# Gate products of the recurrent mixer moved to the state section of the round before, and level products on all 64 columns

### What does this kernel compute?

```python
def rwkv7_group(p, ...):
    r, k, v, xw, xa, xg = split_cols(p, RWKV_SPLITS)      # after mixing with the token before
    w = -softplus(-(w0 + tanh(xw) @ w_decay_up)) - 0.5
    decay = exp(-exp(w))
    a = sigmoid(a0 + xa @ a_up)
    g = sigmoid(xg) @ g_up                                # the gate: 160 -> 1024
    kk = k * k_k / norm(k * k_k)
    k = k * (1.0 + (a - 1.0) * k_a)
    def step(state, inp):
        sa = einsum('bhvk,bhk->bhv', state, -kk_t)
        state = state * w_t + sa * (kk_t * a_t) + v_t * k_t
        return state, einsum('bhvk,bhk->bhv', state, r_t)
    _, y = scan(step, s0, ...)
    yn = layer_norm_per_head(y) * lnx_w + lnx_b
    bonus = sum(r * k * r_k) * v
    return (yn + bonus) * g
```

### What was edited?

The gate products of round i + 1 (two accumulating pairs of matmuls, 256 columns each, one pair a lane) leave the gap after `product(2)`. Each pair now follows its lane's first state product in round i, and their target moves from PSUM bank 4g + 2 to 4g. ScalarE's copy of the result moves from the sigmoids to behind `applied`, and the output products wait for it. Separately, `first`, `product` and `doubled` now stream all 64 columns of each block instead of every needed 32, and the copies pick the needed half from PSUM.

```diff
--- before.py
+++ after.py
@@ -182,8 +182,8 @@
 
 
     PD = steps("prep_d", "km kv kk cs k2 bp bo at b0 bk rt", "km kv cs k2 bp kk bo at b0 bk rt")
-    PA = steps("prep_a", "kq gg root sg aa am e1 e2 ta tb tc", "kq root sg aa gg am e1 e2 ta tb tc")
-    PT = steps("prep_t", "kn wa g rb bs tr")
+    PA = steps("prep_a", "kq gg root sg aa am e1 e2 ta tb tc", "kq root sg aa am e1 e2 gg ta tb tc")
+    PT = steps("prep_t", "kn wa g rb bs tr", "kn wa rb bs g tr")
     CD = steps("core_d", "l0 l1 x0 t0 x1 z1 x2 z2 x3 z3 x4 z4 x5 r2 mt n1 n2 s2 s3")
     CA = steps("core_a", "ey zw c1 c2 c3 c4 c5 ac y1")
     CT = steps("core_t", "ll ln w p1 q1 p2 q2 p3 q3 p4 q4 p5 q5 au ry mn s1 s2 yy")
@@ -333,7 +333,7 @@
 
     BANKS = [dict(kn=lambda g: 2 * g, wa=lambda g: 2 * g + 1, g=lambda g: 2 * g, rb=lambda g: 4 + 2 * g, bs=lambda g: 2 * g,
                   tr=lambda g: 2 * g, tv=lambda g: 2 * g + 1),
-             dict(kn=lambda g: 4 * g + 2, wa=lambda g: 4 * g + 3, g=lambda g: 4 * g + 2, rb=lambda g: 4 * g + 2,
+             dict(kn=lambda g: 4 * g + 2, wa=lambda g: 4 * g + 3, g=lambda g: 4 * g, rb=lambda g: 4 * g + 2,
                   bs=lambda g: 4 * g + 3, tr=lambda g: 4 * g + 2, tv=lambda g: 4 * g + 3)]
 
     def bank(i, g, what):
@@ -399,8 +399,8 @@
     def half_of(x, lv, w):
         return x.rearrange("p (n k b) -> p n k b", k=2, b=1 << lv)[:, :, w, :]
 
-    def packed(x, lv):
-        return x.rearrange("p (a n b) -> p a n b", a=4, b=1 << lv)
+    def packed(x):
+        return x.rearrange("p (a c) -> p a c", a=4)
 
     def scalar(act, split_first):
         act.wait_ge(pre_d, 2)
@@ -421,7 +421,7 @@
         def product(i, lv):
             for g in lanes:
                 CT.wait(act, g, i, f"p{lv}")
-                CA.done(act.activation(half(pp[g][:, :, :], lv, 0), packed(ps[:, 4 * g, 0:P], lv), ACT.Copy), g, f"c{lv}")
+                CA.done(act.activation(half(pp[g][:, :, :], lv, 0), half(packed(ps[:, 4 * g, 0:T]), lv, 0), ACT.Copy), g, f"c{lv}")
 
         def applied(i):
             for g in lanes:
@@ -481,7 +481,6 @@
             product(i, 2)
             if more:
                 sigmoids_a(act, i + 1)
-                gate_a(act, i + 1)
                 key_gain_a(act, i + 1)
             else:
                 exponentials(0)
@@ -499,7 +498,9 @@
             if not more:
                 exponentials(3)
             applied(i)
-            if not more:
+            if more:
+                gate_a(act, i + 1)
+            else:
                 exponentials(5)
             preload(act, ACT.Sqrt)
             if more:
@@ -847,7 +848,7 @@
                     cd(i, g, name, dve.copy_predicated(xx[g][:, w, :, w:CH:2].rearrange("p (h b) c -> p h b c", h=2),
                                                        mk[:, 1, w * CH + w:(w + 1) * CH:2].bitcast(I32).unsqueeze(1).unsqueeze(1)
                                                        .to_broadcast([P, 2, 2, CH // 2]),
-                                                       ps[:, 4 * g:4 * g + 2, w * P:w * P + CH].rearrange("p h (b c) -> p h b c", b=2)))
+                                                       ps[:, 4 * g:4 * g + 2, w * P:(w + 1) * P].rearrange("p h (b c k) -> p h b c k", b=2, k=2)[:, :, :, :, w]))
 
         def doubled(i, lv):
             for w in range(2) if lv < 5 else (1,):
@@ -856,7 +857,7 @@
                         CT.wait(dve, g, i, f"q{lv}")
                     cd(i, g, f"z{lv}" if w and lv < 5 else f"x{lv}", dve.copy_predicated(
                         half(xx[g][:, w, :, :], lv, w), level(lv, w).to_broadcast([P, 4, CH >> (lv + 1), 1 << lv]),
-                        packed(ps[:, 4 * g + 1, 0:P] if w else ps[:, 4 * g, T:T + P], lv)))
+                        half(packed(ps[:, 4 * g + 1, 0:T] if w else ps[:, 4 * g, T:2 * T]), lv, w)))
 
         def state(i):
             for g in lanes:
@@ -1044,11 +1045,11 @@
                 ins = pe.matmul(bank(i, k, "wa")[:, o], lwa(n, k)[r, :], lora_in(0)[r, :], start=True, stop=True)
             PT.done(ins, g, "wa")
 
-    def gate_t(pe, i):
-        for g in lanes:
+    def gate_t(pe, i, which=lanes):
+        for g in which:
             n = 2 * i + g
             if i:
-                PD.wait(pe, g, i, "km")
+                CD.wait(pe, g, i - 1, "n2")
             pe.matmul(bank(i, g, "g")[:, T:2 * T], lwa(n, 2), lora_in(1), start=True, stop=False)
             PT.done(pe.matmul(bank(i, g, "g")[:, T:2 * T], lwa(n, 3), lora_in(2), start=False, stop=True), g, "g")
 
@@ -1062,8 +1063,6 @@
     def spread_k_t(pe, i):
         for g in lanes:
             PD.wait(pe, g, i, "kv")
-            if i:
-                PA.wait(pe, g, i, "gg")
             PT.done(spread(pe, bank(i, g, "rb")[:, 0:T], rk[2 * (i % 2) + g][:, 4:8]), g, "rb")
 
     def bonus_t(pe, i):
@@ -1092,7 +1091,6 @@
 
     def tensor(pe):
         mm = pe.matmul
-        HC = CH // 2
         four = [(hd, b) for hd in range(2) for b in range(2)]
         quads = [(w, b, hd, cc) for w in range(2) for b in range(2) for hd in range(2) for cc in range(2)]
         def unused(bank, n):
@@ -1126,10 +1124,10 @@
                 av = ar[q].rearrange("p a (c t) -> p (a c) t", t=CH)
                 for turned, b, hd, cc in quads:
                     c = 2 * b + cc
-                    o = P * turned + CH // 2 * b
+                    o = P * turned + CH * b
                     n_, t_ = av[rows(hd), c ^ 1, :], bk[q][rows(hd), 0, CH * c:CH * c + CH]
-                    ins = mm(ps[rows(cc ^ turned), 4 * g + hd, o:o + CH // 2], t_ if turned else n_,
-                             n_[:, 1:CH:2] if turned else t_[:, 0:CH:2], start=True, stop=True)
+                    ins = mm(ps[rows(cc ^ turned), 4 * g + hd, o:o + CH], t_ if turned else n_,
+                             n_ if turned else t_, start=True, stop=True)
                 CT.done(ins, g, "ln")
 
         def applied_v(i):
@@ -1148,8 +1146,8 @@
                 CD.wait(pe, g, i, "t0" if lv == 1 else f"x{lv - 1}")
                 for u, (hd, b) in enumerate(four):
                     for cc in range(2):
-                        ins = mm(ps[rows(1 - cc), 4 * g, u * HC:(u + 1) * HC], lm[g][rows(cc), hd, b, 0:CH],
-                                 half_of(xx[g][rows(cc), 0, u, :], lv, 0), start=True, stop=True)
+                        ins = mm(ps[rows(1 - cc), 4 * g, u * CH:(u + 1) * CH], lm[g][rows(cc), hd, b, 0:CH],
+                                 xx[g][rows(cc), 0, u, :], start=True, stop=True)
                 CT.done(ins, g, f"p{lv}")
 
         def doubled(i, lv):
@@ -1161,9 +1159,9 @@
                     for cc in range(2):
                         k, f = rows(cc), rows(1 - cc)
                         if lv < 5:
-                            mm(ps[k, 4 * g, T + u * HC:T + (u + 1) * HC], xx[g][f, 1, u, :], half_of(pp[g][f, u, :], lv, 0),
+                            mm(ps[k, 4 * g, T + u * CH:T + (u + 1) * CH], xx[g][f, 1, u, :], pp[g][f, u, :],
                                start=True, stop=True)
-                        ins = mm(ps[f, 4 * g + 1, u * HC:(u + 1) * HC], pp[g][f, u, :], half_of(xx[g][f, 1, u, :], lv, 1),
+                        ins = mm(ps[f, 4 * g + 1, u * CH:(u + 1) * CH], pp[g][f, u, :], xx[g][f, 1, u, :],
                                  start=True, stop=True)
                 CT.done(ins, g, f"q{lv}")
 
@@ -1222,9 +1220,13 @@
                         s = nn[g][f, 0, :] if c == 1 else st[g][f, 0, :]
                         ins = mm(ps[f, 4 * g + 1, CH * (c - 1):CH * c], mt[g][f, 2 - c, :], s, start=True, stop=True)
                     CT.done(ins, g, f"s{c}")
+                    if i < 3 and c == 1:
+                        gate_t(pe, i + 1, (g,))
             for g in lanes:
                 if i == 3 and g == 0:
                     unused(2, 4)
+                if i < 3:
+                    PA.wait(pe, g, i + 1, "gg")
                 CD.wait(pe, g, i, "s3")
                 for hd in range(2):
                     f = rows(hd)
@@ -1288,8 +1290,6 @@
             if not more:
                 scores(0)
             product(i, 2)
-            if more:
-                gate_t(pe, i + 1)
             doubled(i, 2)
             if not more:
                 scores(1)
```

### Where does the old version spend its time?

One profiled execution on the slowest core, in us unless ns is written; L12 is line 12 of the kernel. 1 busy time (PEld: TensorE's weight loads), 2 busy tenths in 40 slices (PEclk: granted clock), 3 DMA queues, 4 the chain that ended last, 5 costly groups with the idle time before them and its releaser, 6 DMA issues.

```text
span 2646.8 us, 46069 instructions
## 1 busy us (share of the span) xinstructions
PE 2620.4 (99%) x16930; PEld 2258.2 (85%) x16930; DVE 1929.2 (73%) x2947; ACT 1383.2 (52%) x2153; POOL 148.5 (6%) x162
## 2 busy tenths in 40 slices
PE   9999999999999999999999999999999999999998
PEld 8888888889888888888888888888888888888886
DVE  6778676877877877878887666588877656765676
ACT  6555555676544534535565454345455535553554
POOL 5600002201000000000000000000000000000000
PEclk9999999999999999999999999999999999999999
DMA  7555103556788887888778855687665655555554
GB/s 264 178 188 175 58 4 137 176 186 225 266 299 280 287 294 280 291 285 281 281 273 305 292 173 183 201 278 279 245 207 191 193 191 189 190 193 191 189 192 151
DMA packets 159504, 578.42 MB, mean 219 GB/s; under 512 B 18224, under 2 KB 18768, under 8 KB 158288
## 3 DMA queue, kind: packets, MB, share of 16 engines
q1 hardware_dynamic: 156224, 563.59, 61.8%
q10 hardware_dynamic: 2080, 9.46, 1.0%
q0 software_dynamic: 1008, 2.71, 0.4%
HBM read 572.81 MB, written 2.11 MB: 217 GB/s over the span
## 4 chain that ended last, share of the span: by engine, by line
PE 95%; DVE 2%; issue 1%; ACT 1%; POOL 1%; DMA 0%; SPq 0%; ACTq 0%; DVEq 0%; POOLq 0%
PE ps L2742 34%; PE ps L2746 18%; PE ps L2824 12%; PE ps L2825 12%; PE ps L2826 12%; PE ps L1151 1%; PE ps L1802 1%; PE ps L1164 0%; POOL ssm L1900 0%; DVE wlo L2282 0%; DMA raw<-in_stream 0%; PE ps L1100 0%; PE ps L2807 0%; PE ps L2809 0%; PE ps L2808 0%
## 5 line engine op out<-in xcount | busy, mean ns | idle before, releaser
L2282 DVE TENSOR_TENSOR wlo<-raw,whi 128x1024 fp32r<-128x1024 f32 x872 | 1059.0, 1230 | 515.6 <-ACT whi L1933 512.4
L1933 ACT ACTIVATE whi<-raw 128x1024 fp32r<-128x1024 f32 x871 | 904.5, 1057 | 780.2 <-PE ps L2746 371.7
L2742 PE MATMUL ps<-xn,whi 128*128 128x512 f32 x3760 | 941.1, 392 | 2.2 <-ACT whi L1933 0.9
L2742 PEld LDWEIGHTS ps<-xn,whi 128*128 128x128 f32 x3760 | 674.7, 188 | 122.6 <-issue 2.2
L2746 PEld LDWEIGHTS ps<-xn,wlo 128*128 128x128 f32 x3760 | 510.8, 191 | 37.1
L2746 PE MATMUL ps<-xn,wlo 128*128 128x256 f32 x3760 | 520.5, 282 | 0.0
L2824 PE MATMUL ps<-whi,act_in 128*128 128x512 f32 x1120 | 436.1, 389 | 0.0
L2825 PE MATMUL ps<-wlo,act_in 128*128 128x512 f32 x1120 | 435.7, 389 | 0.0
L2826 PE MATMUL ps<-whi,act_in 128*128 128x512 f32 x1120 | 435.7, 389 | 0.0
L2824 PEld LDWEIGHTS ps<-whi,act_in 128*128 128x128 f32 x1120 | 210.2, 188 | 44.7 <-DVE wlo L2282 1.0
L2826 PEld LDWEIGHTS ps<-whi,act_in 128*128 128x128 f32 x1120 | 210.2, 188 | 43.7
(11 more groups left out here) (344 smaller groups left out, 2230.3 us busy)
## 6 DMA issues: line engine op xcount, KB each, us to landing
raw<-in_stream SPq DMA_DIRECT2D x872, 512.0 KB, 4.2
adaw<-in_ada SPq DMA_DIRECT2D x96, 512.0 KB, 5.6
adaq<-in_ada SPq DMA_DIRECT2D x96, 512.0 KB, 5.2
h<-in_xT SPq DMA_DIRECT2D x8, 256.0 KB, 9.1
memx<-in_memT ACTq DMA_DIRECT2D x1, 2048.0 KB, 9.0
gate_row<-gates POOLq DMA_DIRECT2D x2, 1024.0 KB, 7.2
lwa<-in_lora ACTq DMA_DIRECT2D x2, 512.0 KB, 4.4
lwa<-in_lora ACTq DMA_DIRECT2D x1, 1024.0 KB, 7.7
```

The source lines that it names most:

```text
L1933: act.activation(whi[:, r, :], raw[:, r, :], ACT.Copy).then_inc(hi_done, 1)
L2282: dve.tensor_tensor(wlo[:, r, :], raw[:, r, :], whi[:, r, :].bitcast(F32), ALU.subtract)\
L2742: return pe.matmul(ps[:, lin.bank(g, t), :], whi[:, (p0 + s) % RING, c * 512 + t * P:c * 512 + (t + 1) * P], x[:, 2 * s + c, :], start=s + ...
```

### How fast was the old version?

| | |
|---|---|
| time, median of 3 | 2650.13 us |
| profiled execution, its own time | 2648.62 us |
| span of that execution | 2646.8 us |
| TensorE busy | 2620.4 us (99%) |
| VectorE busy | 1929.2 us (73%) |
| ScalarE busy | 1383.2 us (52%) |
| TensorE in the chain that ended last | 95% |

### Faster or slower?

The edit hardly moved the run time (+0.13%).

The changed kernel takes 2653.65 us, the median of 22 runs (2652.02 to 2655.72), against 2650.14 us (2647.62 to 2652.91) for the kernel before on the same chips: ratio 1.0013, 95% interval 1.0007 to 1.0018. The profiled execution took 2652.15 us; its span is 3.5 us longer than before.

A forecast was written before the change was run, and what follows sets the result against it. The prediction took TensorE to bound the kernel and this section. It summed -2.0 us at level 2 and +3.0 us in the state section to +1.0 us: 2651.1 us, between 2647.4 and 2654.5.

The forecast's parts named there:

- 2.0 us removed at level 2: Gate products leaving level 2 in three rounds: 0.4 us back in rounds 1 and 2 each, 1.2 us in round 0.
- 3.0 us added in the state section: Two gate pairs, 1.93 us, put in the state section meet little idle time: 3.0 us added in three rounds.
- That level 2 gives back little: At level 2, VectorE's scans until 341.36 us delay the copies, so rounds 1 and 2 regain 0.4 of 1.93 us.
- That round 0 gives back 1.2 us: At level 2 of round 0, with no low parts in front of the scans, 1.2 us comes back.
- That the state section grows by 1.0 us a round: In the state section the outputs, which had waited for VectorE at 358.65, slide by about 1.0 us.
- The first half: In the state section, the second lane's state product at 357.59 slides by about 1.5 us, past 0.38 us of idle time.
- The second half: In the state section, the outputs, with 0.61 us of idle time before them, slide by only about 1.0 us.
- That 64 columns are free: In the levels' products and doublings, 64-column records take 15 ns each against 17 ns with 32; nothing counted, copies included.

### Why was the prediction right in its direction, and where its sum was off?

**The sum.** The forecast was 2651.1 us, between 2647.4 and 2654.5, added up as 2.0 us removed at level 2 and 3.0 us added in the state section. The measured 2653.65 us is slower, as forecast, and inside the range, but the growth is 3.5 us and not 1.0: the two terms were short by 0.4 and 0.5 us, and two pieces that were counted at nothing came to 0.9 and 0.7 us. No term of the forecast stood behind the upper part of its range.

**Main cause.** The kernel became 3.5 us slower because the gate products cost more where they went than they gave back where they came from. In each of three rounds the state section grew by 0.99 to 1.25 us (3.48 us in all), since TensorE is nearly busy there, while level 2 shrank by only 0.53 us (1.59 us in all), since ScalarE's sigmoids and VectorE's scans behind them were nearly as late there as TensorE. With one of the two matmuls of each gate pair left out, the state section shrank from 10.44 to 9.57 us, by the 0.86 us of TensorE time that went (within 0.01 us), and the outputs start 1.4 us after ScalarE's last gate copy has ended: TensorE's own time is the cost. Beyond the net 1.9 us of the move there are 0.92 us for the 64 columns (0.29 us of it in round 3) and 0.71 us for a standstill of TensorE in round 2.

**That level 2 gives back little: right, and shown.** The prediction said that two scans on VectorE, running until 341.36 us ahead of the level 2 copies, would keep back all but 0.4 us of the 1.93 us. Measured: 0.53 us in the round it was read from. With the scans moved behind the level 3 copies the same distance fell from 3.54 to 2.17 us, against 4.07 us before the change, and the kernel took 2650.05 us (ratio 1.0002, interval 0.9993 to 1.0010).

**That round 0 gives back 1.2 us: wrong.** The reason was that round 0 has no low parts ahead of the scans. It gave back 0.53 us like the others. There the scan does not follow VectorE's own work; it waits for ScalarE's sigmoids. The timeline of the changed kernel, idle time before the operation in brackets:

```profile
306.35 1.42 DVE L791 TENSOR_TENSOR_SCAN cs<-mk,sg 128x256 f32<-128x256 f32 x2 [0.88 <-ACT sg L370]
```

The kernel before has the same wait, 0.85 us, so it could have been read. In round 1 of the kernel before it is the sigmoid too, and not the low parts: its row is

```profile
339.43 0.47 ACT L370 ACTIVATE sg<-ps,par 128x256 f32<-128x256 f32 x1
```

which ends at 339.90 us, and the first scan starts at 339.94. An engine with less to do was taken for an engine that is done sooner. The term of 2.0 us removed should have been 1.6.

**That the state section grows by 1.0 us a round: a quarter short.** The first half was right: the state product of the second step slid by 1.52 us behind the first one (3.75 us instead of 2.23), for which about 1.5 had been forecast. The second half took the 0.61 us of idle time ahead of the outputs for slack that the slide would eat up to 0.5 us of. It ate 0.25 us. Part of that idle time is the link from the state product over VectorE to the outputs, which moves along with its cause; 0.36 us of it is still there. The term of 3.0 us should have been 3.5 (3.48).

**That 64 columns are free: nearly.** The pace of bursts was read right, but a level, with its two bursts, still takes 0.05 to 0.06 us more with twice the columns (3.22 us between the products of levels 3 and 4, against 3.16), and there are five levels in each of four rounds. With the 64 columns alone the levels of a round grew by 0.26 to 0.30 us (the kernel took 2650.72 us against 2649.11, ratio 1.0005, interval 0.9996 to 1.0014), about 1 us in all, where the prediction counted nothing.

The Trainium skill, page "TensorE: Matmul & The Clock Gate", section "Wait — 56ns, not 53.3ns?", says that the distance between starts of matmuls has a floor of about 25 ns that a matmul of 32 columns cannot get under. These traces have records that start closer than that, 17 ns apart on average (64 records in 1.07 us), spread over four quadrants of 64x64; whether the floor holds within one quadrant, and so is why halving the columns saved so little, no run here shows.

**What the prediction did not see.** In round 2 TensorE stands still for 0.87 us inside a burst, against 0.18 us before. Every kernel with the gate moved has 0.80 to 1.17 us at that place; with only the 64 columns there is none, and `applied` to the first state product takes 4.75 us as in round 1. The profile shows no wait. What causes it was not tried and stays open; it was counted, not explained.

**What the columns were worth, which the prediction had no term for.** The forecast treated the two halves of the change as a sum. They are not: the gate move with the 32 columns of before took 2666.34 us (ratio 1.0065, interval 1.0051 to 1.0078), because the granted clock fell from 1.0 to 0.5 at the new idle time of level 2, for 17.1 us in each of rounds 0 to 2 of the profiled execution (2672.89 us). With 64 columns and the same idle time it stayed at 1.0, and with 32 columns and the idle time removed it stayed at 1.0 too (2649.48 us, ratio 0.9997, interval 0.9987 to 1.0007). Priced at 0.3 us a round, the columns avoid a loss of about 7 us in a round in which the clock falls: 41.64 us for round 1 with 32 columns, 34.89 us with 64.

### What carries over to other kernels?

Before work is moved out of a gap on the engine in the chain, ask when the next engine would be ready without it: here only 0.53 of the 1.93 us was TensorE's alone to give back. Idle time at the destination counts as room only when the work behind it does not move along with what is inserted; a link through another engine stays as long as it was. And when two edits come together, measure each alone: one may be a small cost that guards the other from a large one.

### What did the hardware show that I had not expected?

- One idle stretch of 1.3 us on TensorE, in a stream of 32-column float32 matmuls, came with a fall of the granted clock from 1.0 to 0.5 (from 0.7 us into the idle time to 0.6 us behind it), which lasted 17.1 us in all three rounds though TensorE's records show it busy throughout once the idle time was over. The same stretch among 64-column matmuls was followed by nothing. The records here show only the levels 1.00 and 0.50 (2.4 and 1.2 GHz), and values between them only in slices that hold a transition (0.90, 0.56).
  The Trainium skill, page "TensorE: Matmul & The Clock Gate", section "What's actually happening", gives these two levels, 1.2 and 2.4 GHz, and none between them; the trace agrees.
- Twice the columns in float32 matmuls on 64x64 quadrants added 0.05 to 0.06 us to the two bursts of a level, of about 1.1 us each.
- Standstills of TensorE without a wait in the profile, inside the burst ahead of the first state product: 0.18 us before and 0.80 to 1.17 us in round 2 of every kernel with the gate moved, and single ones in other rounds (0.38 us in round 0 with the scans moved back, 0.46 us in round 3 with half the gate pairs). Their length changes with the program though that burst is the same.
